# Two unused SBUF tiles taken out ahead of stationary matmul operands

**Profile.** One profiled execution on the slowest core, in us unless ns is written; L12 is line 12 of the kernel. 1 busy time (PEld: TensorE's weight loads), 2 busy tenths in 40 slices (PEclk: granted clock), 3 DMA queues, 4 the chain that ended last, 5 costly groups with the idle time before them and its releaser, 6 DMA issues. The chain is left out here.

```text
span 4044.3 us, 48110 instructions
## 1 busy us (share of the span) xinstructions
PE 3694.4 (91%) x17280; PEld 3017.9 (75%) x17280; DVE 2592.1 (64%) x3745; ACT 1822.6 (45%) x1842; POOL 179.6 (4%) x171
## 2 busy tenths in 40 slices
PE   8688629999999999975999769999999999999999
PEld 4577527888888888854887558888888888888887
DVE  7326438999999999974531632887877534444444
ACT  1226216777777777751333422343444432222222
POOL 0000020111001111102000000000000000000000
PEclk9899859999999999986999779999999999999999
DMA  7410128999999999984331012344445446556554
GB/s 300 158 53 1 48 100 337 384 382 385 384 386 387 382 384 382 384 335 154 107 94 60 21 68 94 133 167 173 163 156 185 164 176 222 191 186 202 191 190 146
DMA packets 222108, 851.13 MB, mean 210 GB/s; under 512 B 19536, under 2 KB 89424, under 8 KB 146832
## 3 DMA queue, kind: packets, MB, share of 16 engines
q1 hardware_dynamic: 202800, 756.94, 51.2%
q10 hardware_dynamic: 9216, 58.72, 3.5%
q0 software_dynamic: 9952, 33.57, 2.4%
HBM read 745.91 MB, written 103.25 MB: 210 GB/s over the span
## 5 line engine op out<-in xcount | busy, mean ns | idle before, releaser
L1387 DVE TENSOR_TENSOR w_low<-w_raw,w_high 128x2048 fp32r<-128x2048 f32 x399 | 907.4, 2288 | 71.0 <-ACT w_high L1316 69.0
L1316 ACT ACTIVATE w_high<-w_raw 128x2048 fp32r<-128x2048 f32 x399 | 765.8, 1919 | 300.4 <-PE ps L125 161.7
L2339 DVE TENSOR_TENSOR uv_lo<-uv_raw,uv_hi 128x2048 fp32r<-128x2048 f32 x128 | 293.4, 2293 | 635.4 <-ACT uv_hi L2196 635.2
L123 PE MATMUL ps<-w_high,xT_high 128*128 128x512 f32 x1056 | 428.3, 406 | 20.3 <-issue 20.3
L124 PE MATMUL ps<-w_low,xT_high 128*128 128x512 f32 x1056 | 412.0, 390 | 0.0
L125 PE MATMUL ps<-w_high,xT_low 128*128 128x512 f32 x1056 | 411.8, 390 | 0.0
L123 PE MATMUL ps<-h4T_high,uv_hi 128*128 128x512 f32 x1024 | 410.3, 401 | 0.5 <-DVE uv_lo L2339 0.5
L123 PE MATMUL ps<-uv_hi,w_hi 128*128 128x512 f32 x1024 | 398.4, 389 | 2.6 <-issue 2.6
L125 PE MATMUL ps<-h4T_high,uv_lo 128*128 128x512 f32 x1024 | 399.4, 390 | 0.0
L124 PE MATMUL ps<-h4T_low,uv_hi 128*128 128x512 f32 x1024 | 398.9, 390 | 0.0
L124 PE MATMUL ps<-uv_lo,w_hi 128*128 128x512 f32 x1024 | 398.3, 389 | 0.0
(11 more groups left out here) (481 smaller groups left out, 6362.9 us busy)
## 6 DMA issues: line engine op xcount, KB each, us to landing
w_raw<-in_w_gate_up SPq DMA_DIRECT2D x267, 1024.0 KB, 6.9
w_raw<-in_w_down SPq DMA_DIRECT2D x132, 1024.0 KB, 7.5
uv_raw<-in_peer_u SPq DMA_DIRECT2D x64, 1024.0 KB, 5.1
uv_raw<-in_peer_v SPq DMA_DIRECT2D x64, 1024.0 KB, 5.0
a_rows<-a_out SPq DMA_DIRECT2D x128, 256.0 KB, 2.1
g_rows<-spread ACTq DMA_DIRECT2D x16, 2048.0 KB, 6.5
qT<-g_rows SPq DMA_DIRECT2D x32, 1024.0 KB, 8.8
qT<-a_rows SPq DMA_DIRECT2D x64, 512.0 KB, 8.2
```

The costliest lines, as they stand in the source:

```text
L123: pe.matmul(out, l_hi, r_hi, start=first, stop=False)
L1316: act.activation(w_hi[:, n % SPLIT, :], w_raw[:, n % RAW, :], ACT.Copy).then_inc(s_wh, 1)
L1387: dve.tensor_tensor(w_lo[:, n % SPLIT, :], w_raw[:, n % RAW, :], w_hi[:, n % SPLIT, :].bitcast(F32), ALU.subtract).then_inc(s_wl, 1)
L2339: dve.tensor_tensor(uv_lo[:, n % 2, :], uv_raw[:, n % 2, :], uv_hi[:, n % 2, :].bitcast(F32), ALU.subtract).then_inc(s_lo, 1)
```

**Timings so far.**

- median of 3 runs: 4046.72 us (4046.0 to 4048.07)
- profiled execution, its time: 4046.0 us
- its span in the trace: 4044.3 us
- TensorE matmuls (PE) busy: 3694.4 us, 91%
- weight loads (PEld) busy: 3017.9 us, 75%
- VectorE (DVE) busy: 2592.1 us, 64%
- ScalarE (ACT) busy: 1822.6 us, 45%
- DMA: 851.13 MB, mean 210 GB/s

**Reference program.**

```python
# first block: 32 experts, 4 per token, tokens sorted into blocks of 128 rows of one expert
def expert_block(args):
    xe, e = args
    gu = xe @ w_gate_up[e] + b_gate_up[e]
    g = jnp.minimum(gu[:, :D_FF], SWIGLU_LIMIT)
    u = jnp.clip(gu[:, D_FF:], -SWIGLU_LIMIT, SWIGLU_LIMIT)
    act = (u + 1.0) * (g * jax.nn.sigmoid(SWIGLU_ALPHA * g))
    return act @ w_down[e] + b_down[e]

# second block: 16384 rows of u_tab and v_tab, 8 heads x 16 chosen per token
def one_block(args):
    h_blk, i_blk, g_blk = args
    u_sel = u_tab[i_blk]
    act = jax.nn.gelu(jnp.einsum('td,thkd->thk', h_blk, u_sel).astype(jnp.float32))
    w = (g_blk * act).astype(h.dtype)
    return jnp.einsum('thk,thkd->td', w, v_tab[i_blk])
```

**Modification.** Two tiles that no instruction reads or writes are no longer declared. All tiles declared behind them in the same stage start 432 x 4 = 1728 bytes lower per partition (expert stage) and 376 x 4 = 1504 bytes lower (last stage).

```diff
@@ -1180,7 +1180,6 @@
     pick = sb(stage, "pick", [96, P], BF16)
     cur = sb(stage, "cur", [P, 1], I32)
     xe = sb(stage, "xe", [P, D])
-    sb(stage, "room_xT", [P, 432])
     xT_hi, xT_lo = (sb(stage, f"xT_{x}", [P, 2, 4 * P], F32R) for x in ("high", "low"))
     gm = sb(stage, "gm", [P, CH])
     sg = sb(stage, "sg", [P, CH])
@@ -2029,7 +2028,6 @@
         second_hot = sb(routing, "second_hot", [P, HOTS, 4, P])
         spread = sb(routing, "spread", [P, PK, HALF])
     wf = sb(stage, "wf", [P, GROUP, SEQ])
-    sb(stage, "room_w", [P, 376])
     w_hi, w_lo = (sb(stage, f"w_{x}", [P, 2, GROUP, SEQ], F32R) for x in ("hi", "lo"))
     spread_flat = spread[:, :, :].rearrange("p k n -> p (k n)")
     (s_scr, s_tk, s_ex, s_exd, s_sel, s_selt, s_selh) = (
```

**Outcome.** Slower: a run takes 1.2% more time than it did.

The changed kernel takes 4094.17 us (median of 4, 4093.8 to 4094.44) where the one before takes 4047.02 (median of 4, 4046.0 to 4048.07): 1.0116 of it, 95% interval 1.0102 to 1.0131, or 47 us more. Its profiled execution took 4094.44 us, its span is 4092.7 us.

A forecast was written before the change was run, and what follows sets the result against it. The prediction took TensorE to bound both changed stages. To the unchanged time of 4046 us it added 7824 matmuls x 5 ns = 39 us, so 4086 us, range 4040 to 4155.

The forecast's parts named there:

- TensorE sets the pace in both stages: Expert and last stage: TensorE's row is full or all but full, so only a matmul's pace can move the end.
- It moves addresses: Expert and last stage: no instruction or wait removed; xT and hidT slide down 1728 bytes, w_hi and w_lo 1504.
- 5 ns on each of 7824 matmuls, 39 us: Expert and last stage: 7824 matmuls change their address relation, each an estimated 5 ns slower, 39 us, giving 4086 us.
- whole loss: Expert and last stage: upper case for the 7824 matmuls; as much again as this loss adds 105 us, giving 4152.
- The transposes load xe at another offset and start 0.23 us later all the same, so distances may not matter: Transposes after a 512-column matmul: if relative addresses don't matter, time stays 4046 us; chance of the same 0.35.

**Why the prediction held, and what of it did not.**

**The main cause.** A matmul that streams 512 columns of fp32r starts every 226.7 ns when the stationary tiles of its triple (the three products of one step) stand from the moving operand as in the kernel before, and every 233.4 ns when they stand 544 bytes off that place: (695.8 us / 1023 triples) / 3 and (716.2 / 1023) / 3 in the sums over `v`. The granted clock is 1.00 in both stages of both kernels. TensorE had no gap in either stage (busy in both kernels for 1060 of 1060 us of the expert stage, and in the sums over `v` for 691 of 691 us before and 680 of 680 after), so the loss is seen in the time: 20.4 us in the sums over `v` and 26.5 in the expert stage, 46.9 of the 48.4 us between the two profiled executions; the medians are 47 us apart. Putting back 192 and 224 bytes of padding, which makes the distances 512 and 768, gave 4047.98 us against 4047.15 before.

**"TensorE sets the pace in both stages": right.** The expert stretch of 1060 us is full of matmuls in both kernels, 4903 before and 4793 after.

**"It moves addresses": right, and what counts is the distance of the stationary from the moving tile.** With weights, activations and pads all shifted together, the stationary tiles stood at the changed kernel's places, 2048 bytes higher, and at their old distances, and both stages kept their old lengths (1147.3 us where it was 1146.9, and 697.2 where it was 695.8). In the same run the dots with `u`, which the change had left alone, were given a distance of 544 bytes and went from 824.8 to 840.9 us.

**Which distances cost: what the forecast left open.** It knew of the old place and the new one. By the runs distances of 256 and 512 (expert stage) and 768 (sums over `v`) cost nothing; 32 and 320 (expert stage) and 64, 128 and 544 (sums over `v`) all cost. Modulo 256, 320 is 64 and 544 is 32, so the costly places tried are three: 32, 64 and 128.

**"5 ns on each of 7824 matmuls, 39 us": the term that was mis-sized.** It was the author's estimate, a third of a "whole loss" that no run shows (105 us over 7824 matmuls, 13.4 ns each). Nothing in the rows of before gives the size of the new loss; that the sum came near is luck. Measured in its place: 6.6 ns in the sums over `v`, 20.4 / 3072 us, and 5.7 ns on average in the expert stage, 26.5 us / 4653 products between the two ends of the measured stretch. The distance is not what makes the loss smaller there: it is 64 modulo 256, and at 64 the sums over `v` lost 20.4 us too. Bias products and transposes stand between the units of the expert stage; that they lower the mean is not shown. So 47 us came where 39 were forecast, within the range.

**"The transposes load xe at another offset and start 0.23 us later all the same, so distances may not matter": a row that does not carry over.** `xe`, 1024 x 4 bytes with the pad of 1728 behind it, stands 5824 bytes ahead of the old `xT` and did not move: a distance of 320 in both kernels, that of the new `xT`. By the unrounded starts, over the 33 blocks, the transposes begin 231 ns on average after the last product with `hidT` in the kernel before and 238 ns in the kernel after; with only `hidT` and `w_lo` moved it was 238 as well. So these 7 ns came with `hidT` and not with `xe`. The transposes of `hid`, which is declared 14336 bytes, 7 x 2048, behind `xT` and so stood at distance 0 in the kernel before, began 232 ns after such a product, so a load of `xe` at 320 bytes shows no loss: the row was true. But these loads are of plain fp32 tiles (median 141 ns, where those of `xT_high` take 188), and what they cost did not tell what the loads of fp32r tiles cost.

**VectorE and ScalarE are not the cause, and nothing points to the DMA queues.** In the sums over `v` of the changed kernel VectorE was busy for 290 of 680 us and ScalarE for 189, yet all 1024 products of `w_hi` with `uv_lo` were 395 or 396 ns long (median 389 before). The DMA's busy share there was 0.55, and 0.56 in the last stage of the kernel before; the pads that restored the time changed no instruction.

That the reads of the two tiles disturb each other is the author's inference from the distance being the only thing that counted: moving the stationary tiles by 64 bytes relative to the moving ones cost 20.4 us in the sums over `v`, 6.6 ns a matmul. By what path they meet is not shown.

**What to carry to other kernels.**

When TensorE is full and every matmul loads a new stationary tile, the distance of stationary from moving tile is worth a test with a small pad between them. Here 32 bytes off the good place cost 25.0 us in the expert stage, and distances of 256, 512 and 768 from it cost nothing, so pads of 192 and 224 bytes did what 1728 and 1504 had done. Measure the pace as the time from the first to the last start of a long group divided by its matmuls: a loss of 6.6 ns disappears in starts that are rounded to 10 ns, and it was worth 1.2% here. A tile that nobody reads may be holding others in place, so time the kernel without it before taking it for waste.

**What the runs showed that was not expected.**

- The period: distances of 256, 512 and 768 bytes from the place of before are free, 128 costs 17.5 us in the sums over `v`, and 64 and 544 (32 modulo 256) cost 20.4 us.
- The loss is not shared by load: with only the tile of one load in three (`w_lo`) 544 bytes off, the sums over `v` took 716.1 us, the whole loss; with the other two loads off instead they took 711.6, and 695.8 with none. Nor does it always fall on the same product: with `w_lo` off the product beside which it is loaded was the longest (median 400 ns, and 389 for the one that uses it), with `xT_low` off it was the one that uses it (397, and 392). Why is open.
- No distance tried made either stage shorter than before, 226.7 ns a matmul in the sums over `v`.
